# The rows of x by a DMA of their own instead of eight transposes, in a streamed eight-core block

## The chip, the cores and the metric

The kernel runs on the 8 cores of one Trainium2 chip. The metric is device time in microseconds (us) of the slowest core. The engines are named as the profile names them: PE is TensorE's matmul, PEld its weight load, DVE is VectorE, ACT is ScalarE, POOL is GpSimd, SP is SyncE, and a q behind a name is that engine's sequencer.

## What is computed

One residual block over x, 1024 frames of 1024 channels, all in float32:

```
xn   = rmsnorm(x, norm_mix_g)
proj = xn @ w_in                       # h, gate b, gate c, v: 512 columns each
y    = [ b * causal_conv3(c * h) , causal_pool(v; windows 2, 4, 8, 16) @ pool_w * scale ]
x    = x + y @ w_out
hid  = square(relu(rmsnorm(x, norm_mlp_g) @ w_ff1))    # 4096 wide
x    = x + hid @ w_ff2
out  = rmsnorm(x, norm_final_g)
```

## The kernel before

**Tiling.** Each core has 128 frames (one partition each) and 16 frames of look-back, the halo. All 8 cores read all the weights. The weights are cut into 78 pieces (PIECES, line 66), of one, two or four blocks of 128 rows by 512 columns; a block is 256 KB. Their order is the order of the work: v and the first part of h mixed, then h, c, b, the out projection, and then the MLP in eight chunks of 512 hidden channels, ff1 of a chunk ahead of ff2 of the chunk before. The names V_END, H_END, C_END, B_END, OUT_END, FF1_END and FF2_END are the numbers of the last pieces of these parts; V_END is 5, H_END 8.

**The stream.** SyncE issues the weights' transfers one after the other into a ring of 32 raw blocks (line 316, load). It waits only for the ring's places to come free. All loads use its one queue, so what is issued first is served first. The order at the start is written out by hand (lines 326 to 340): the head with the first block, two pieces, the rest of x transposed, pieces 3 to 6, the halo's rows twice, pieces 7 to 9, the pool map, the halo's bands, and the rest.

**The split.** The matmuls run in float32r, three for each block: high times high, and two with a low part. ScalarE copies each raw piece to its high part (split_hi, line 399), VectorE subtracts that from the raw piece for the low part (split_lo, line 518). Both go through the pieces in order, and everything else that they do (evictions, squares, the convolution) stands at a fixed place between two pieces. TensorE does the same (loop at line 895): products of a piece wait for its high part, and from the third pass or the second on for its low part.

**The activations.** x comes transposed (channels on partitions) from the host, since the matmuls need it so. x_t(k) is its block k in SBUF. The frames with their channels side by side, the tile x_rows, are needed too: ScalarE squares and sums them for the first norm (line 435), whose result is first used when v is evicted (line 447), and the residual is added to them. Before the change they are made on the chip: ahead of piece V_END + 1 TensorE transposes the eight blocks into two PSUM banks (line 901), VectorE copies each bank to SBUF behind its split of piece V_END + 1 (line 591), and ScalarE's square waits for both copies behind its split of piece V_END + 2. The identity for the transposes is made by GpSimd at the start, and TensorE's wait for it stands at line 899; later transposes (the halo's gates at line 868, the products z and b, the stream at line 882, the hidden) use it as well.

**The end.** The last pieces of ff2 are halved by columns (lines 776 to 813), so that the residual and the last norm can begin on the first half; what is behind the last matmul is a short chain over VectorE and ScalarE and two stores.

Of the kernel before, what the change touches and what calls it, by code (L numbers as in the profile page):

```python
# [8 lines left out]
P = 128  # L9
SEQ = 1024  # L10
D = 1024
D_FF = 4 * D
T = SEQ // CORES
# [9 lines left out]
KB = D // P  # L23
JB = WIDE // P
NH = D // WIDE
# [98 lines left out]
BANK_U, BANK_POOL, BANK_HALO_T, BANK_Z, BANK_B = 2, 3, 4, 5, 6  # L124
BANK_OUT = (0, 2)
BANK_XT2 = (4, 7, 1, 3)
BANK_ROWS = (1, 2)
BANK_FF1 = (5, 6)
BANK_HID = (4, 7)
BANK_FF2 = (1, 3)  # L130
# [30 lines left out]
def build(nc):  # L161
# [3 lines left out]
    def dram(name, shape, kind="ExternalInput"):  # L165
        return nc.dram_tensor(name, shape, F32, kind=kind).ap()

    head_in = dram("head", [P, HEAD])
    x_t_rest_in = dram("x_t_rest", [P, REST])
    halo_in = dram("x_halo", [HALO, D])  # L170
    map_in = dram("pool_map_head", [P, GROUPS * P + GROUPS * HALO])
    halo_bands_in = dram("halo_bands", [2 * HALO, GROUPS * T])
# [3 lines left out]
    with ExitStack() as ctx:  # L176
# [3 lines left out]
        def sem(name):  # L180
            return ctx.enter_context(nc.semaphore(name))
# [8 lines left out]
        x = sb("x_rows", [P, D])  # L190
# [4 lines left out]
        ident = sb("ident", [P, P])  # L195
# [24 lines left out]
        psum = [ctx.enter_context(nc.psum_tensor(f"bank{b}", [P, WIDE], F32)) for b in range(8)]  # L220

        x_t_rest_landed = sem("x_t_rest_landed")
        rows_transposed, x_ready = sem("rows_transposed"), sem("x_ready")
        halo_landed, halo_bands_landed = sem("halo_landed"), sem("halo_bands_landed")
        pool_map_landed, gain_ready, stored = sem("pool_map_landed"), sem("gain_ready"), sem("stored")
        raw_landed = [sem(f"raw_landed{s}") for s in range(LANDINGS)]
# [41 lines left out]
        def wide(n):  # L268
            return slice(n * WIDE, (n + 1) * WIDE)
# [19 lines left out]
        def x_t(k):  # L289
            at = REST + SMALL + k * T if k < PAIR else (k - PAIR) * T  # L290
            return front_and_raw[:, at:at + T]
# [23 lines left out]
        @block.sync  # L315
        def _(sp):
            def load(t):
                group = TRANSFERS[t]
                freed = freed_by(group.stop - 1, RAW_BLOCKS)
                if t >= LANDINGS:  # L320
                    freed = max(freed, TRANSFERS[t - LANDINGS].stop)
                if freed:
                    sp.wait_ge(w_lo_ready, freed)
                sp.dma_start(raw[:, in_raw(group.start, group.stop)], source(group)).then_inc(raw_landed[t % LANDINGS], 16)  # L324

            sp.dma_start(front_and_raw[:, REST:FRONT + WIDE], head_in).then_inc(raw_landed[0], 16)
            load(1)
            load(2)
            sp.dma_start(front_and_raw[:, 0:REST], x_t_rest_in).then_inc(x_t_rest_landed, 16)
            for n in range(3, V_END + 2):  # L330
                load(n)
            for i in range(2):

                sp.dma_start(halo[i * HALO:(i + 1) * HALO, :], halo_in).then_inc(halo_landed, 16)
            for n in range(V_END + 2, H_END + 2):
                load(n)
            sp.dma_start(pool_map_head[:, :], map_in).then_inc(pool_map_landed, 16)
            sp.dma_start(halo_bands[:, :], halo_bands_in).then_inc(halo_bands_landed, 16)
            for t in range(H_END + 2, len(TRANSFERS)):
                load(t)  # L340
            for i, at in enumerate(QUARTERS):
                sp.wait_ge(scaled, i + 1)
                sp.dma_start(out[:, at], result[:, at]).then_inc(stored, 16)
            sp.wait_ge(stored, 16 * (1 + len(QUARTERS)))
# [50 lines left out]
        def _(act):  # L395
# [35 lines left out]
            for n in range(V_END + 1, len(PIECES)):  # L431
                split_hi(n)
                if n == V_END + 2:
                    act.wait_ge(x_ready, NH)
                    nc.scalar.activation(squares, x[:, :], ACT.Square, accum_out=sumsq[:, 0:1]).then_inc(squared, 1)
                if n == V_END + 3:
                    act.wait_ge(halo_landed, 32)
# [79 lines left out]
        def _(dve):  # L517
# [63 lines left out]
            for n in range(V_END + 1, len(PIECES)):  # L581
                split_lo(n)
                if n == FF1_END[CHUNKS - 1] + 6:
# [1 line left out]
                    dve.wait_ge(piece_done, FF2_END[CHUNKS - 3][1] + 1)  # L585
                    nc.vector.scalar_tensor_tensor(x[:, wide(1)], psum[BANK_FF2[1]][:, :], inv_mean[:, 2:3],
                                                   x[:, wide(1)], ALU.mult, ALU.add).then_inc(all_but_last_added, 1)
                if n == V_END + 1:
                    for half in range(NH):
                        dve.wait_ge(rows_transposed, half + 1)  # L590
                        nc.vector.tensor_copy(x[:, wide(half)], psum[BANK_ROWS[half]][:, :]).then_inc(x_ready, 1)
                if n == H_END:
                    dve.wait_ge(squared, 2)
                    nc.vector.tensor_scalar(meansq[:, 0:2], sumsq[:, 0:2], 1.0 / D, EPS, ALU.mult,
# [109 lines left out]
        def _(pe):  # L704
# [162 lines left out]

            def transpose_halo_gates():

                pe.wait_ge(c_halo_ready, 1)  # L870
                pe.wait_ge(h_ready, 2)
                for i, src in enumerate((h_halo, c_halo)):
                    for j in range(JB):
                        last = nc.tensor.transpose(halo_gates[:, i * JB + j, :], src[:, j * P:(j + 1) * P],  # L874
                                                   ident[0:2 * HALO, 0:2 * HALO])
                last.then_inc(halo_gates_transposed, 1)
# [17 lines left out]

            for n in range(2, len(PIECES)):
                p = PIECES[n]
                if n == V_END + 1:

                    pe.wait_ge(ident_ready, 1)
                    for k in range(KB):  # L900
                        done = nc.tensor.transpose(psum[BANK_ROWS[k // JB]][:, k % JB * P:(k % JB + 1) * P], x_t(k),  # L901
                                                   ident[:, :])
                        if k % JB == JB - 1:
                            done.then_inc(rows_transposed, 1)
                if p.kind == "ff1" and p.k0 == 0 and p.c >= 2:
                    pe.wait_ge(hid_ready, p.c - 1)
                if n == V_END + 1:
                    pe.wait_ge(xt_ready, KB)
                if n == B_END + 1:
                    products(n, transpose_b, 8).then_inc(piece_done, 1)  # L910
                elif n == OUT_END[1]:
                    products(n, lambda: transpose_stream(0), 6).then_inc(piece_done, 1)
                elif n == OUT_END[1] + 1:
                    products(n, lambda: transpose_stream(1), 6).then_inc(piece_done, 1)
                elif p.kind == "ff2" and p.c == CHUNKS - 2 and p.n == 1:
                    quarters_of(n).then_inc(piece_done, 1)
                elif n >= LAST_PIECES.start:
                    if n == LAST_PIECES.start:
                        last_products()
                elif p.kind in BANK_HALO:  # L920
                    products(n)
                    halo_products(n).then_inc(piece_done, 1)
                else:
                    products(n).then_inc(piece_done, 1)
                if n == H_END + 1:
                    pool_sums()
                if n == C_END:
                    pool_maps()
                if n == B_END - 1:
                    transpose_halo_gates()  # L930
                    pe.wait_ge(z_ready, 1)
                    transpose_blocks(BANK_Z, z_sb, z_transposed)
                for c in range(CHUNKS):
                    if n == FF1_END[c] + TRANSPOSE_LAG[c]:
                        transpose_hidden(c)
# [65 lines left out]
```

## Time and profile before

| | us |
|---|---|
| median of 3 runs | 160.81 |
| lowest and highest | 160.54, 160.89 |
| the profiled execution's own time | 160.35 |
| its span on the slowest core (5) | 158.6 |
| spans of cores 0 to 7 | 158.4, 158.6, 158.4, 157.9, 158.5, 158.6, 158.3, 158.5 |
| granted TensorE clock of cores 0 to 7 | 0.987, 0.989, 0.995, 0.994, 0.994, 0.985, 0.994, 0.993 |

The profiled execution is one run of the eight cores with the hardware profiler on. Its span goes from the first to the last instruction of a core; its own time is 1.75 us longer. Most rows are of core 5. Cores have the same program, and differ in their data and in when their transfers land.

### The profile page before, as it was taken

How to read it: one execution, taken by the hardware profiler on the slowest of the kernel's cores; microseconds unless marked ns; L12 is line 12 of the kernel's file. 1: busy time of each engine (PE TensorE's matmuls, PEld its weight loads, DVE VectorE, ACT ScalarE, POOL GpSimd, SP SyncE). 2: the span in 40 equal slices, each digit the busy share in tenths (PEclk: the TensorE clock that was granted, in tenths of full speed). 3: DMA queues.
4: the chain of work that ended last, by engine and by line, in shares of the span. 5: the costliest groups of instructions: out<-in, count | busy, mean ns of one | idle time of the engine just before them, and what ended most of it. 6: DMA issues, size and time to landing. Idle time of an engine off the chain costs nothing.

```text
span 158.6 us, 2632 instructions; the slowest of 8 cores (157.9 to 158.6 us)
## 1 busy us (share of the span) xinstructions
PE 148.8 (94%) x712; PEld 123.0 (78%) x712; DVE 126.7 (80%) x151; ACT 118.0 (74%) x152; POOL 10.3 (6%) x25
## 2 busy tenths in 40 slices
PE   6988999999999999999999999999999999999920
PEld 6955888778888888788888888888888888889920
DVE  0647753869898989999995996979988987699952
ACT  3376539599898939598959969599779877879331
POOL 4282004000000000000000000000000000000020
PEclk9999999999999999999999999999999999999985
DMA  4899999999999999999999999999999999995003
GB/s 152 224 306 328 330 318 341 370 324 343 341 339 335 331 347 347 339 331 353 285 316 341 337 341 331 357 341 335 322 366 331 342 337 340 333 297 209 0 0 132
DMA packets 9485, 47.94 MB, mean 302 GB/s; under 512 B 1088, under 2 KB 1344, under 8 KB 5632
## 3 DMA queue, kind: packets, MB, share of 16 engines
q1 hardware_dynamic: 9328, 47.52, 89.7%
q10 hardware_dynamic: 144, 0.26, 0.4%
q8 instruction: 6, 0.10, 0.2%
q14 instruction: 7, 0.06, 0.1%
HBM read 47.25 MB, written 0.52 MB: 301 GB/s over the span
## 4 chain that ended last, share of the span: by engine, by line
PE 87%; DMA 6%; ACT 1%; DVE 1%; SPq 1%; issue 1%; DVEq 0%; ACTq 0%
PE bank L772 71%; DMA raw<-weights 6%; PE bank L787 3%; PE bank L820 3%; PE bank L823 3%; PE bank L829 3%; PE bank L854 1%; PE bank L857 1%; ACT w_hi L405 1%; PE bank L865 1%; PE bank L885 1%; PE bank L901 1%; SPq L324 1%; PE bank L874 0%; ACT mixer L503 0%
## 5 line engine op out<-in xcount | busy, mean ns | idle before, releaser
L522 DVE TENSOR_TENSOR w_lo<-raw,w_hi 128x1024 fp32r<-128x1024 f32 (+2 forms) x78 | 102.8, 1357 | 17.5 <-ACT w_hi L405 16.4
L405 ACT ACTIVATE w_hi<-raw 128x1024 fp32r<-128x1024 f32 (+2 forms) x78 | 87.6, 1161 | 15.1 <-DMA raw<-weights 12.3
L772 PE MATMUL bank<-w_hi,xt_hi 128*128 128x512 f32 x96 | 30.0, 405 | 1.2 <-ACT w_hi L405 1.2
L772 PE MATMUL bank<-w_lo,xt_hi 128*128 128x512 f32 x96 | 29.1, 394 | 0.2 <-DVE w_lo L522 0.2
L772 PE MATMUL bank<-w_hi,xt_lo 128*128 128x512 f32 x96 | 28.6, 391 | 0.0
L772 PEld LDWEIGHTS bank<-w_lo,xt_hi 128*128 128x128 f32 x96 | 17.8, 189 | 5.4 <-issue 1.8
L772 PE MATMUL bank<-w_lo,left_hi 128*128 128x512 f32 x72 | 21.8, 391 | 0.0
L772 PE MATMUL bank<-w_hi,left_hi 128*128 128x512 f32 x72 | 21.7, 392 | 0.0
L772 PE MATMUL bank<-w_hi,left_lo 128*128 128x512 f32 x72 | 21.7, 391 | 0.0
L772 PEld LDWEIGHTS bank<-w_hi,xt_hi 128*128 128x128 f32 x96 | 17.3, 190 | 5.0 <-issue 2.0
L772 PEld LDWEIGHTS bank<-w_hi,xt_lo 128*128 128x128 f32 x96 | 18.0, 188 | 4.0
L772 PEld LDWEIGHTS bank<-w_hi,left_lo 128*128 128x128 f32 x72 | 13.4, 188 | 2.8
L772 PEld LDWEIGHTS bank<-w_lo,left_hi 128*128 128x128 f32 x72 | 13.4, 188 | 2.8
L772 PEld LDWEIGHTS bank<-w_hi,left_hi 128*128 128x128 f32 x72 | 13.3, 188 | 2.6
L391 POOL TENSOR_TENSOR mixer<-x_rows,mixer 128x512 f32<-128x512 f32 x1 | 1.3, 1294 | 122.6 <-DVE x_rows L667 122.6
L490 ACT ACTIVATE mixer<-bank 128x512 f32<-128x512 f32 x8 | 4.7, 591 | 5.2 <-PE bank L772 5.2
L820 PE MATMUL bank<-w_hi,halo_t 128*128 128x512 f32 x24 | 7.3, 392 | 0.0
L823 PE MATMUL bank<-w_lo,halo_t 128*128 128x512 f32 x24 | 7.3, 390 | 0.0
L835 PE MATMUL bank<-ones 128*128 128x128 f32 x24 | 5.5, 427 | 1.5 <-DVE ones L567 1.5
L835 PEld LDWEIGHTS bank<-ones 128*128 128x128 f32 x24 | 5.2, 331 | 1.4 <-issue 1.4
L662 DVE TENSOR_TENSOR left_lo<-bank,left_hi 128x512 fp32r<-128x512 f32 x8 | 5.5, 685 | 0.4 <-ACT left_hi L497 0.4
L492 ACT ACTIVATE hid<-mixer 128x512 f32<-128x512 f32 x8 | 5.1, 634 | 0.7
(100 smaller groups left out, 103.4 us busy)
## 6 DMA issues: line engine op xcount, KB each, us to landing
raw<-weights SPq DMA_DIRECT2D x30, 1024.0 KB, 19.0
raw<-weights SPq DMA_DIRECT2D x26, 512.0 KB, 16.1
raw<-weights SPq DMA_DIRECT2D x3, 256.0 KB, 13.5
raw<-head SPq DMA_DIRECT2D x1, 480.0 KB, 3.2
raw<-x_t_rest SPq DMA_DIRECT2D x1, 384.0 KB, 7.5
pool_map_head_sb<-pool_map_head SPq DMA_DIRECT2D x1, 288.0 KB, 16.9
out<-mixer SPq DMA_DIRECT2D x2, 128.0 KB, 2.2
out<-mixer ACTq DMA_DIRECT2D x1, 256.0 KB, 2.3
```

What stands on the lines that cost most here:

```text
L324: sp.dma_start(raw[:, in_raw(group.start, group.stop)], source(group)).then_inc(raw_landed[t % LANDINGS], 16)
L405: nc.scalar.activation(w_hi[:, in_split(n)], raw[:, in_raw(n, n + 1)], ACT.Copy).then_inc(w_hi_ready, 1)
L490: nc.scalar.activation(relu[c % 2], psum[BANK_FF1[c % 2]][:, :], ACT.Relu).then_inc(relu_ready, 1)
L492: nc.scalar.activation(hid[:, c % 2, :], relu[c % 2], ACT.Square).then_inc(hid_ready, 1)
L522: nc.vector.tensor_tensor(w_lo[:, in_split(n)], raw[:, in_raw(n, n + 1)], w_hi[:, in_split(n)].bitcast(F32), ALU.subtract).then_inc(w_lo_r ...
L662: nc.vector.tensor_tensor(hid_lo[:, c % 2, :, :], by_block(psum[BANK_HID[c % 2]][:, :]), hid_hi[:, c % 2, :, :].bitcast(F32), ALU.subtract ...
L772: done = nc.tensor.matmul(target(p), stationary, moving, start=first and i == 0, stop=last and i == 3 * p.nk - 1)
L787: done = nc.tensor.matmul(psum[BANK_LAST[q]][:, 0:QUARTER], block_of(p, kk)[activations == "lo"], (w_lo if weights == "lo" else w_hi)[:, a ...
L820: nc.tensor.matmul(psum[BANK_HALO[p.kind]][:, :], halo_t[:, p.k0 + kk, :], w_hi[:, split_block(n, kk)], start=first and kk == 0, stop=False)
L823: done = nc.tensor.matmul(psum[BANK_HALO[p.kind]][:, :], halo_t[:, p.k0 + kk, :], w_lo[:, split_block(n, kk)], start=False, stop=last and ...
L829: last = nc.tensor.transpose(psum[bank][:, j * T:(j + 1) * T], src[:, j * P:(j + 1) * P], ident[:, :])
L835: nc.tensor.matmul(psum[BANK_WARM][:, 0:P], ones[:, :], ones[:, :], start=True, stop=True)
```

## The change

A new input holds the core's 128 rows of x. SyncE issues one transfer of them, 128 partitions of 4 KB, behind the load of piece 6 and ahead of the halo's rows. The transposes, the two copies and their semaphores and banks go. ScalarE's square waits for the landing. TensorE's wait for the identity moves into transpose_halo_gates, which is now the first user.

```diff
@@ SyncE
             for n in range(3, V_END + 2):
                 load(n)
+            sp.dma_start(x[:, :], x_in).then_inc(x_landed, 16)
             for i in range(2):
                 sp.dma_start(halo[i * HALO:(i + 1) * HALO, :], halo_in).then_inc(halo_landed, 16)
@@ ScalarE
                 if n == V_END + 2:
-                    act.wait_ge(x_ready, NH)
+                    act.wait_ge(x_landed, 16)
                     nc.scalar.activation(squares, x[:, :], ACT.Square, accum_out=sumsq[:, 0:1]).then_inc(squared, 1)
@@ VectorE
-                if n == V_END + 1:
-                    for half in range(NH):
-                        dve.wait_ge(rows_transposed, half + 1)
-                        nc.vector.tensor_copy(x[:, wide(half)], psum[BANK_ROWS[half]][:, :]).then_inc(x_ready, 1)
@@ TensorE
             def transpose_halo_gates():
+                pe.wait_ge(ident_ready, 1)
                 pe.wait_ge(c_halo_ready, 1)
...
-                if n == V_END + 1:
-                    pe.wait_ge(ident_ready, 1)
-                    for k in range(KB):
-                        done = nc.tensor.transpose(psum[BANK_ROWS[k // JB]][:, k % JB * P:(k % JB + 1) * P], x_t(k),
-                                                   ident[:, :])
-                        if k % JB == JB - 1:
-                            done.then_inc(rows_transposed, 1)
```

## Rows read from the trace of the kernel before

**Rows 1.** The page: engines' busy time, slices of the DMA engines, chain by engine.
```profile
PE 148.8 (94%) x712; PEld 123.0 (78%) x712; DVE 126.7 (80%) x151; ACT 118.0 (74%) x152; POOL 10.3 (6%) x25
DMA  4899999999999999999999999999999999995003
GB/s 152 224 306 328 330 318 341 370 324 343 341 339 335 331 347 347 339 331 353 285 316 341 337 341 331 357 341 335 322 366 331 342 337 340 333 297 209 0 0 132
PE 87%; DMA 6%; ACT 1%; DVE 1%; SPq 1%; issue 1%; DVEq 0%; ACTq 0%
```

**Rows 2.** Stretches: busy of PE, PEld, DVE, ACT, POOL; clock, DMA share, GB/s.
```profile
20.00:40.00 20.00, 20.00 (x98) 16.28 (x97) 13.80 (x15) 15.27 (x17) 1.92 (x2) 1.00 0.99 339
120.00:145.00 25.00, 25.00 (x126) 20.99 (x125) 21.16 (x22) 20.66 (x25) 0.00 (x0) 1.00 0.99 326
```

**Rows 3.** The page's DMA issues: count, KB each, median us to landing.
```profile
raw<-weights SPq DMA_DIRECT2D x30, 1024.0 KB, 19.0
```

**Rows 4.** Waits of SyncE's queue: us in total, times, longest us.
```profile
SPq L323 <- DVE w_lo L522: 101.6, 46, 6.3
```

**Rows 5.** Chain that ended last, in order of time: start us, us, what.
```profile
20.87 0.87 PE bank L901 x8
```

**Rows 6.** Groups of instructions between 20 and 22.8 us.
```profile
L901 PE MATMUL bank<-ident,raw 128*128 128x128 f32 x8 | 1.0, 272 | 0.0
L591 DVE COPY x_rows<-bank 128x512 f32<-128x512 f32 x2 | 1.3, 686 | 1.8 <-PE bank L901 1.8
L435 ACT ACTIVATE mixer<-x_rows 128x1024 f32<-128x1024 f32 x1 | 1.1, 1062 | 2.6 <-DVE x_rows L591 2.6
```

**Rows 7.** Timeline, core 5: start us, us, engine, line, operation.
```profile
5.55 1.24 SPq L334 DMA_DIRECT2D halo_rows<-x_halo  x2
26.62 1.29 POOL L386 TENSOR_TENSOR bands_sb<-bands_sb,ident 128x512 f32<-128x512 f32 x1 [0.20 <-POOL bands_sb L382]
28.44 1.92 ACT L405 ACTIVATE w_hi<-raw 128x2048 fp32r<-128x2048 f32 x1 [0.61 <-DMA raw<-weights]
32.42 0.66 ACT L418 ACTIVATE v_halo<-bank,rstd 32x512 f32<-32x512 f32 x1
33.23 1.13 PE L854 MATMUL bank<-bands_sb,mixer 128*128 128x128 f32 x8
```

**Rows 8.** The transfer of core 5 issued at 19.6 us.
```profile
L324 SPq DMA_DIRECT2D raw<-weights x1: 328/328/328, 19.6 to 19.6; - x1
DMA to landing us min/median/max: 24.3/24.3/24.3
```

**Rows 9.** Timeline, core 5, around the eviction of b.
```profile
42.23 3.76 ACT L405 ACTIVATE w_hi<-raw 128x2048 fp32r<-128x2048 f32 x2
47.91 0.69 ACT L418 ACTIVATE mixer<-bank,rstd 128x512 f32<-128x512 f32 x1
49.47 0.60 PE L829 MATMUL bank<-ident,mixer 128*128 128x128 f32 x4
```

**Rows 10.** The transfer of core 1 issued at 125.3 us.
```profile
L324 SPq DMA_DIRECT2D raw<-weights x1: 327/327/327, 125.3 to 125.3; - x1
DMA to landing us min/median/max: 17.3/17.3/17.3
```

**Rows 11.** Timeline, core 1, 142 to 146 us.
```profile
142.74 1.06 ACT L405 ACTIVATE w_hi<-raw 128x1024 fp32r<-128x1024 f32 x1
143.97 1.23 DVE L522 TENSOR_TENSOR w_lo<-raw,w_hi 128x1024 fp32r<-128x1024 f32 x1 [0.46 <-ACT w_hi L405]
145.59 0.65 PE L787 MATMUL bank<-w_lo,left_hi 128*128 128x256 f32 x4
```

**Rows 12.** Timeline, core 6, 145 to 148 us.
```profile
145.12 1.06 ACT L405 ACTIVATE w_hi<-raw 128x1024 fp32r<-128x1024 f32 x1 [0.81 <-DMA raw<-weights]
146.35 1.23 DVE L522 TENSOR_TENSOR w_lo<-raw,w_hi 128x1024 fp32r<-128x1024 f32 x1 [0.25 <-ACT w_hi L405]
147.99 0.61 PE L772 MATMUL bank<-w_lo,left_hi 128*128 128x512 f32 x2
```

More of the change, by code:

```diff
@@ L126 @@
 BANK_XT2 = (4, 7, 1, 3)
-BANK_ROWS = (1, 2)
 BANK_FF1 = (5, 6)
@@ L169, in build @@
     x_t_rest_in = dram("x_t_rest", [P, REST])
+    x_in = dram("x_rows_in", [T, D])
     halo_in = dram("x_halo", [HALO, D])
@@ L222, in build @@
         x_t_rest_landed = sem("x_t_rest_landed")
-        rows_transposed, x_ready = sem("rows_transposed"), sem("x_ready")
+        x_landed = sem("x_landed")
         halo_landed, halo_bands_landed = sem("halo_landed"), sem("halo_bands_landed")
@@ L989 @@
         head, before = pool_constants(core)
-        in_maps.append({"x_halo": np.ascontiguousarray(halo),
+        in_maps.append({"x_rows_in": np.ascontiguousarray(rows), "x_halo": np.ascontiguousarray(halo),
                         "x_t_rest": np.ascontiguousarray(rows_by_partition(rows.T)[:, PAIR * T:]),
```

## The prediction

> **What bounds the kernel now.** I read the page first [rows 1]. TensorE is busy in 94% of the span, and the chain that ended last runs over TensorE for 87% of it, over a DMA for 6%. So a microsecond taken from TensorE's program looks like a microsecond gained. The line of the DMA engines under it says something else: they stand at nine tenths from the third slice to the 36th of 40. The table by stretch makes it sharper [rows 2]: from 20 to 40 us the sixteen DMA engines are busy for 0.99 of the time and move 339 GB/s, from 120 to 145 us again 0.99, and 326 GB/s. There is no hole in which another transfer could run. The issues show why [rows 3]: a transfer of 1 MB lands 19.0 us after it is issued; at some 330 GB/s that is over 5 MB standing in the queue. SyncE does wait for free places in the ring of raw weights, 101.6 us in 46 waits, the longest 6.3 us [rows 4], but the queue behind it never runs dry, so these waits don't set when a transfer lands. The landing of each transfer is given by the bytes ahead of it alone.
>
> So two streams run side by side: TensorE's program, and the weights. A piece of weights lands, ScalarE splits off the high part, VectorE the low part, and the matmuls read them. The chain of waits shows TensorE because the weights come just in time. The question is how much "just" is.
>
> **What goes.** The eight transposes are one piece of the chain, 0.87 us long [rows 5]; their group has 1.0 us of busy time, with overlaps, and no idle time before it [rows 6]. The two copies are 1.3 us of VectorE, which sat 1.8 us in front of them, and ScalarE sat 2.6 us for them before its square of the rows [rows 6]. 0.87 us is the largest gain that the transposes can give; the copies lie beside TensorE's work.
>
> **What comes.** One transfer of 128 x 4 KB, 0.524 MB, queued behind all of v and h's second piece, ahead of the halo rows and of all weights from h's third piece on. At 339 GB/s it is 1.55 us, at 326 GB/s 1.61 us [rows 2]; I take 1.56 us, as the early stretch is the longer one. A single slice of the page moves between 285 and 370 GB/s in the stream [rows 1], so 1.4 to 1.85 us are kept as ends for one landing's shift. Below nothing it can't be: no byte is taken out of the queue. All landings behind it are later by that, up to the last.
>
> The Trainium skill, HBM Reference, Specifications (TRN2), gives about 358 GB/s to each core while both cores of a pair stream. By that figure the transfer is an estimated 1.46 us; the trace's 326 to 339 GB/s [rows 2] lie below it, and the sum goes by them.
>
> The small items: SyncE issues one more DMA. The two halo transfers cost it 1.24 us together at 5.55 us [rows 7], so one costs some 0.6 us, at a time when landings are over 10 us behind the issues: hidden by the queue. The wait for the identity moves to the halo gates and is long satisfied there: nothing. GpSimd waits for the pool map's landing, its last band operation begins at 26.62 and takes 1.29 us [rows 7]; 1.56 us later that is 29.5 us against the pool sums at 33.23 us: hidden by 3.7 us. ScalarE's new wait for the rows stands behind the split of a piece that lands after them on the same queue: nothing.
>
> **Where TensorE's gain goes first.** Behind the transposes TensorE runs 0.87 us early. At 28.44 us ScalarE begins the split of the second piece of c, after 0.61 us of waiting for its landing; behind it stands the eviction of v, its second half 32.42 + 0.66 = 33.08 us, and TensorE's pool sums begin at 33.23 us [rows 7]. Now that split begins at 30.0 us and ends at 31.9 us, the two evictions take the next 1.2 us or so, and the pool sums can't begin before about 33.2 us. Of the 0.87 us nearly nothing is left; by this row the change is at zero at 33 us.
>
> **The middle.** The first out piece with k0 = 0 is issued at 19.6 us and lands 24.3 us later, at 43.9 us [rows 8]; ScalarE takes it as the second of two splits that end at 45.99 us, and the eviction of b ends at 48.60 us, 0.87 us ahead of its transposes at 49.47 us [rows 9]. 1.56 us later it ends at 50.16 us: TensorE stands some 0.7 us. Core by core this varies.
>
> **The end of the stream.** Here it is decided, as nothing behind gives time back. Core 1: the second transfer of chunk 6, half 1, is issued at 125.3 us and lands 17.3 us later, at 142.6 us [rows 10]. ScalarE starts on it at once, 142.74 to 143.80 us, VectorE waits for that, 143.97 to 145.20 us, and the matmul that reads the low part begins at 145.59 us [rows 11]. The cover is 145.59 - 145.20 = 0.39 us, less the 0.17 us that a hand-over takes (143.80 to 143.97), so 0.22 us. With the landing 1.56 us later TensorE is 1.56 - 0.22 = 1.34 us behind its schedule of before. Core 6: ScalarE waited 0.81 us for a landing and began at 145.12 us, VectorE 146.35 to 147.58 us, the matmul at 147.99 us [rows 12]: cover 0.41 - 0.17 = 0.24 us, delay 1.32 us. Nothing of TensorE's earlier gain or loss is added, since these landings don't hang on TensorE; the larger delay stands alone. The other cores have more cover at their tightest piece; I put them at 0.5 to 1.0 us. Core 1 stood at 158.6 us and was level with the slowest, so the span becomes about 159.9 us. The rest behind the last matmul is unchanged.
>
> **Sum.** Spans of 158.6 us go to 159.8 or 159.9 us; the profiled execution's own time, 160.35 us with 1.75 us around its span, to 161.6 us. The median of the runs, 160.81 us, stands 0.46 us above the profiled one; with +1.2 us (the landings of another execution scatter, so I take a tenth off the worst core's) I predict 162.0 us.
>
> **Rivals.** *The transfer is hidden.* Busy DMA engines needn't be full ones: if 0.5 MB more rode along, for instance because the engines wait on HBM latency for part of their 0.99, the landings at the end would move by less than the 0.22 us of cover, and the 0.87 us stays, as far as v's eviction lets it. That ends on the other side: 160.0 us. For it: the page's slices reach 366 and 370 GB/s [rows 1], so the engines can carry more than their mean for a while. Against it: 5 MB of backlog without a hole. It decides at a shift of 0.22 us; 5%. The Trainium skill, DMA: Bandwidth & Descriptors, rules for kernel authors, says to issue a DMA early and wait for it late so that its fixed cost is overlapped; followed to its end it gives this case. *Gain and loss cancel.* The shift wears off to 0.3 to 0.5 us by the end, or the gain dies at the eviction while the end is covered: 160.5 to 161.1 us, 6%. *The middle decides.* If the shift at the end is about 1 us, the stop at b's transposes (0.7 us) and the end agree, 161.5 us, 17%. *More than the shift.* The rows' transfer takes its upper end of 1.85 us, the tail's landings bunch, or the splits on ScalarE fall behind each other: 162.9 us or more, 6%. *The change doesn't do what it says:* the rows land too late and ScalarE stands. They lie ahead, in the queue, of the piece that it splits just before, so this has under 1%, and is in the last. The forecast itself (161.6 to 162.8 us) has 66%.
>
> **Numbers.** What a measurement of this kernel tells from no change is about 0.2%, 0.32 us. Faster 5%; within 0.32 us 6%, which is the case in which the two cancel; slower 89%. The range of 161.2 to 162.8 us takes in the forecast and the case of the middle and leaves out some 17% at both ends.
>
> **What would show it.** Right: the group of transposes gone, DVE's copies gone; the DMA engines at 0.99 as before, with 48.04 MB on the SP queue in place of 47.52; the last landings near 148.6 us; in the last 10 us the matmuls begin to wait for VectorE's low parts, which wait for ScalarE, which waits for the DMA, and the chain that ended last gets a larger DMA share; ScalarE no longer waits 2.6 us before the square; pool sums still near 33.2 us. Wrong: landings at the end within 0.3 us of before (then the transfer was hidden, and the time falls), or a rate over 345 GB/s in the second half. If the landings are 1.5 us late and the time isn't, my cover of 0.2 us was mis-sized. If the time rises with early landings, the cause is elsewhere, and TensorE's granted clock (1.00 in all stretches of [rows 2]) is the next thing to read.

## The result, and the profile after

The changed kernel took 163.41 us (median of 4 executions, 162.70 to 163.89) against 160.72 us for the kernel before in the same comparison: a ratio of 1.0156, 95% interval 1.0133 to 1.0180. It is slower, by 2.7 us where 1.2 us were forecast, and the time lies above the range. In three later comparisons the same kernel stood at 1.0078, 1.0084 and 1.0109 times the kernel before (experiments below). Ratios and the table of spans use only executions in which both dies ran alike; those in which one die showed a lower granted clock and ran longer are left out (four of the eight of e13).

The profiled execution took 163.39 us, with 1.8 us around a span of 161.6 us. The spans of its cores show first that the cores no longer agree; before they lay between 157.9 and 158.6 us.

```profile
core 0: 159.1 us, clock 0.995
...
core 4: 159.0 us, clock 0.990
core 5: 160.0 us, clock 0.993
core 6: 161.1 us, clock 0.988
core 7: 161.6 us, clock 0.991
```

The page of the changed kernel, core 7, with the lines that answer to [rows 1, 3], the queue's total, and the new issue:

```profile
PE 148.6 (92%) x704; PEld 121.1 (75%) x704; DVE 127.2 (79%) x149; ACT 118.5 (73%) x152; POOL 11.2 (7%) x25
DMA  4999999999999999999999999999999999992003
GB/s 129 245 296 328 332 326 353 357 329 351 345 351 318 343 347 355 335 359 308 322 318 325 345 339 335 361 349 322 317 325 350 338 337 351 335 285 103 6 0 130
q1 hardware_dynamic: 9472, 48.04, 89.1%
DMA 48%; PE 32%; DVE 6%; ACT 5%; issue 4%; SPq 2%; DVEq 0%; ACTq 0%
raw<-weights SPq DMA_DIRECT2D x30, 1024.0 KB, 19.9
x_rows<-x_rows_in SPq DMA_DIRECT2D x1, 512.0 KB, 13.4
```

The bytes are there (48.04 MB), the DMA engines are as full as before, and the chain that ended last has turned from 87% TensorE and 6% DMA to 32% and 48%: the kernel now waits for its weights. The table by stretch (columns as in [rows 2]) gives no slower stream and no lower clock on this core; 334 GB/s stand where 326 did, on core 7 before as on core 5:

```profile
20.00:40.00 20.00, 19.10 (x91) 15.46 (x90) 12.59 (x13) 14.80 (x17) 3.47 (x2) 1.00 1.00 343
120.00:145.00 25.00, 24.79 (x114) 19.89 (x113) 21.49 (x20) 20.64 (x25) 0.00 (x0) 1.00 1.00 334
```

ScalarE's square of the rows has lost its 2.6 us of waiting [rows 6]; its group between 0 and 50 us reads:

```profile
L436 ACT ACTIVATE mixer<-x_rows 128x1024 f32<-128x1024 f32 x1 | 1.0, 1042 | 0.0
```

The eviction of v, timeline of core 7 (answers to [rows 7]):

```profile
30.25 1.92 ACT L406 ACTIVATE w_hi<-raw 128x2048 fp32r<-128x2048 f32 x1 [2.56 <-DMA raw<-weights]
...
33.23 0.66 ACT L419 ACTIVATE v_halo<-bank,rstd 32x512 f32<-32x512 f32 x1
...
34.03 1.13 PE L851 MATMUL bank<-bands_sb,mixer 128*128 128x128 f32 x8 [0.90 <-ACT v_halo L419]
```

ScalarE stands 2.56 us for the landing (0.61 us on core 5 before, 0.34 us on core 7), the two evictions follow its split, and TensorE waits 0.90 us for them. The pool sums start at 34.03 us, not at 33.2 us; on core 7 before they started at 33.54 us. The early gain is gone here, and more than gone.

The end of the stream, timeline of core 7 (answers to [rows 11, 12]):

```profile
146.09 2.13 ACT L406 ACTIVATE w_hi<-raw 128x1024 fp32r<-128x1024 f32 x2 [1.52 <-DMA raw<-weights]
...
147.30 0.71 PE L784 MATMUL bank<-w_hi,left_hi 128*128 128x256 f32 x4 [0.67 <-ACT w_hi L406]
...
148.69 0.71 PE L784 MATMUL bank<-w_lo,left_hi 128*128 128x256 f32 x4 [0.21 <-DVE w_lo L523]
```

Read downwards: ScalarE waits for the DMA, TensorE for ScalarE's high part, then for VectorE's low part. The chain of waits gives the same pieces in a row, and ahead of them:

```profile
127.72 18.24 DMA raw<-weights
```

That transfer was issued at 127.7 us and landed 18.2 us later, at 146.0 us. The same transfer landed at 140.2 us on core 7 before, and at 142.6 us on core 1 [rows 10].

The last weights of all show how the cores part. The issues of the last two transfers on core 7, changed kernel:

```profile
L324 SPq DMA_DIRECT2D raw<-weights x2: 328/328/328, 133.4 to 135.6; - x2
DMA to landing us min/median/max: 15.1/15.9/16.7
```

and of the last one, same core, kernel before:

```profile
L324 SPq DMA_DIRECT2D raw<-weights x1: 328/328/328, 133.0 to 133.0; - x1
DMA to landing us min/median/max: 14.5/14.5/14.5
```

135.6 + 15.1 = 150.7 us against 133.0 + 14.5 = 147.5 us: 3.2 us later, where the bytes explain 1.56 us. On the eight cores together the last weights land at 149.06 us on average (148.2 to 150.7) against 147.38 us (147.0 to 147.5): the mean moved by 1.68 us, core 4 by 0.9 us, core 7 by 3.2 us. "Last landing" below always means this: the issue of the last weight transfer plus its time to landing.

How core 7's excess looks is read from stretches of 2 us at the end. Changed kernel, core 7:

```profile
145.00:147.00 2.00, 1.63 (x13) 1.38 (x12) 1.12 (x2) 0.91 (x1) 0.00 (x0) 1.00 0.49 176
147.00:149.00 2.00, 1.49 (x10) 1.35 (x11) 1.68 (x2) 1.81 (x3) 0.00 (x0) 1.00 0.17 66
149.00:151.00 2.00, 2.00 (x12) 1.69 (x11) 1.99 (x3) 1.82 (x3) 0.00 (x0) 1.00 0.04 16
```

and changed kernel, core 4:

```profile
145.00:147.00 2.00, 2.00 (x18) 1.96 (x18) 2.00 (x2) 1.36 (x2) 0.00 (x0) 1.00 0.66 219
147.00:149.00 2.00, 2.00 (x10) 1.67 (x9) 2.00 (x3) 1.90 (x3) 0.00 (x0) 1.00 0.04 16
```

The column before the last is the share of the sixteen DMA engines at work. On core 4 the queue is empty by 149 us. On core 7, from 147 to 149 us, 0.17 of them are still busy, and 0.04 after 149 us, which is no more than one engine of sixteen (1/16 = 0.06). A transfer counts as landed when the last engine has done its share. In the semaphore's steps of core 7's last transfer half of the engines had finished by 146.2 us (before: 145.8), all but one by 148.8 us (147.0), the last at 150.7 us (147.5). The typical engine was 0.4 us late, the last one 3.2 us. The Trainium skill, DMA: Bandwidth & Descriptors, Why a DMA increments its semaphore by 16 and not by 1, says that the engines of one transfer finish independently and that each adds its own step; the trace agrees, with 6.6 us between the first step (144.1 us) and the last.

That lag isn't made at the end. The transfer that core 7 issued at 38.2 us (before: 37.7 us) took, in the changed kernel and then in the kernel before:

```profile
DMA to landing us min/median/max: 20.6/20.6/20.6
DMA to landing us min/median/max: 17.8/17.8/17.8
```

It landed at 58.8 us in place of 55.5 us, already 3.3 us late, while its median engine was 0.9 us late. From there to the end each last step of core 7 comes 2.0 to 5.7 us later than before, its median engine 0.1 to 1.1 us.

**Where TensorE falls behind.** Much of TensorE's delay is made early, ahead of the pool sums. Core 6, timeline; the first line is of the kernel before, the others are of the changed kernel:

```profile
27.62 2.29 DVE L522 TENSOR_TENSOR w_lo<-raw,w_hi 128x2048 fp32r<-128x2048 f32 x1 [1.40 <-ACT w_hi L405]
...
28.16 1.29 POOL L387 TENSOR_TENSOR bands_sb<-bands_sb,ident 128x512 f32<-128x512 f32 x1 [0.20 <-POOL bands_sb L383]
28.21 3.39 DVE L523 TENSOR_TENSOR w_lo<-raw,w_hi 128x2048 fp32r<-128x2048 f32 x1 [2.66 <-ACT w_hi L406]
...
31.75 1.17 PE L769 MATMUL bank<-w_lo,xt_hi 128*128 128x512 f32 x4 [1.41 <-DVE w_lo L523]
```

Before, GpSimd's band operation ended at 27.67 us, 0.05 us behind the start of VectorE's split (start 26.39 us, 1.28 us long). Now the later landing of the pool map and the earlier VectorE put the two on top of each other, the split takes 3.39 us, and TensorE stands 1.41 us for the low part. Its pool sums begin at 34.94 us in place of 33.00 us. On the eight cores of the changed kernel the split takes 2.89 to 3.39 us on five (GpSimd 1.28 to 1.29 us), and on the other three GpSimd takes 3.09 to 3.37 us (the split 2.29 to 2.45 us): the one that starts second is stretched. In the kernel before the split takes 2.29 us on all eight.

Such a delay stays. On core 5 b's transposes began at 49.47 us before [rows 9], and the last transposes of the hidden at 141.23 us; in the changed kernel they begin 1.84 and 1.82 us later:

```profile
51.31 0.60 PE L826 MATMUL bank<-ident,mixer 128*128 128x128 f32 x4
143.05 0.60 PE L826 MATMUL bank<-ident,hid 128*128 128x128 f32 x4
```

TensorE's lateness against the profile of the kernel before, mean of the eight cores, at the first transposes of the hidden (near 69 us) and at the end of its last matmul:

| kernel | near 69 us | last matmul |
|---|---|---|
| change | 1.03 us | 1.71 us |
| change, e5 | 0.61 us | 1.13 us |
| change, e10 | 0.70 us | 0.83 us |
| e1, bytes alone | 0.68 us | 1.52 us |
| e3, bytes late | 0.03 us | 1.25 us |
| e2, no bytes | -0.75 us | -0.09 us |
| e9, before again | -0.03 us | 0.02 us |

In the changed kernel more than half of the mean delay is older than the end of the stream; the rest is added behind 100 us.

### The profile page after: what moved, and what is told of

It reads as the page before. It is cut to its first block, busy times and chain, and to the rows that moved or that the text cites. A ratio compares the mean times of both kernels' runs of the same rounds, so it can differ in the third digit from the quotient of the medians.

```text
span 161.6 us, 2613 instructions; the slowest of 8 cores (159.0 to 161.6 us)
## 1 busy us (share of the span) xinstructions
PE 148.6 (92%) x704; PEld 121.1 (75%) x704; DVE 127.2 (79%) x149; ACT 118.5 (73%) x152; POOL 11.2 (7%) x25
## 3 DMA queue, kind: packets, MB, share of 16 engines
q1 hardware_dynamic: 9472, 48.04, 89.1%
## 4 chain that ended last, share of the span: by engine, by line
DMA 48%; PE 32%; DVE 6%; ACT 5%; issue 4%; SPq 2%; DVEq 0%; ACTq 0%
DMA raw<-weights 48%; PE bank L769 28%; DVE w_lo L523 5%; ACT w_hi L406 3%; PE bank L784 2%; SPq L324 1%; PE bank L826 1%; ACT mixer L472 1%; PE bank L883 1%; ACT mixer L491 0%; ACT mixer L419 0%; ACT mixer L504 0%; ACT zt L468 0%; DVE x_rows L669 0%; DVE mixer L697 0%
## 5 line engine op out<-in xcount | busy, mean ns | idle before, releaser
L832 PE MATMUL bank<-ones 128*128 128x128 f32 x24 | 4.7, 381 | 1.5 <-DVE ones L568 1.5
L832 PEld LDWEIGHTS bank<-ones 128*128 128x128 f32 x24 | 4.5, 293 | 1.4 <-issue 1.4
## 6 DMA issues: line engine op xcount, KB each, us to landing
raw<-weights SPq DMA_DIRECT2D x3, 256.0 KB, 15.1
```

The costliest lines, as they stand in the source:

```text
L832: nc.tensor.matmul(psum[BANK_WARM][:, 0:P], ones[:, :], ones[:, :], start=True, stop=True)
```

## The experiments

Each ratio is against the kernel before in the same comparison, with its 95% interval. The first five carry the mechanism, the rest its size.

**e1: the bytes alone.** The kernel before, its transposes and copies kept, with the same transfer at the same place into a tile that nobody reads.

```
             for n in range(3, V_END + 2):
                 load(n)
+            sp.dma_start(spare[:, :], x_in).then_inc(spare_landed, 16)
```

> The kernel before with the 512 KB transfer at its place of the change, into a spare tile that nobody reads; transposes and copies stay. Theory S (the bytes move every landing behind them by about 1.6 us on the mean, and the end waits for the slowest core's last landings): slower than before by 2 to 3 us, as the change itself, 162.7 to 163.7 us. Rival M (the loss comes from what was moved, the wait of the square and the freed VectorE): within 0.3 us of before. Rival H (a core's TensorE time adds to it): 0.87 us above the changed kernel, 164.2 us.

162.20 us, 1.0100 (1.0074 to 1.0125); last landings 149.20 us on average (148.1 to 150.2). Nothing of the change but its bytes is needed for the loss.

**e2: the change without its bytes.** The transposes and copies gone, the rows of x filled by GpSimd.

```
-            sp.dma_start(x[:, :], x_in).then_inc(x_landed, 16)
+            nc.gpsimd.memset(x[:, :], 1.0).then_inc(x_landed, 1)
```

> The changed kernel without its transfer: GpSimd fills the rows of x with 1.0 before they are needed, so the norm of the mixer and the residual are of another x; all later work is there. Theory S: the 0.87 us of TensorE are nearly lost again at the eviction of v, which stands behind the landing of the second piece of c; the time is 0.0 to 0.4 us under before, 160.3 to 160.7 us. Rival T (TensorE bound throughout): 0.8 to 0.9 us under before, 159.9 us.

160.71 us, 1.0002 (0.9987 to 1.0016). The time didn't fall. The prediction let TensorE's 0.87 us die at the eviction of v. Without the shift it didn't: on core 1 the pool sums begin at 32.59 us without a wait, and TensorE kept 0.80 us to its end.

```profile
32.59 1.13 PE L851 MATMUL bank<-bands_sb,mixer 128*128 128x128 f32 x8
```

Yet the slowest core, which sets the time, is core 5, and it loses its lead near 140 us: ScalarE stands for a landing, and TensorE then for what ScalarE and VectorE deliver late. Timeline of core 5, same kernel:

```profile
136.46 1.06 ACT L406 ACTIVATE w_hi<-raw 128x1024 fp32r<-128x1024 f32 x1 [0.80 <-DMA raw<-weights]
...
140.30 0.70 PE L769 MATMUL bank<-w_hi,left_hi 128*128 128x512 f32 x2 [0.54 <-ACT left_hi L498]
...
141.22 0.71 PE L769 MATMUL bank<-w_lo,left_hi 128*128 128x512 f32 x2 [0.22 <-DVE w_lo L523]
```

Over all executions the mean span of the eight cores fell by 0.40 us (158.48 to 158.08), that of the slowest by 0.15 us (158.90 to 158.75, medians), and the time around the span rose from 1.73 to 1.96 us, as it did in e7, which has the same fill by GpSimd (1.9 us). So TensorE's gain was real up to the end of the stream, where the landings took most of it (table above), and the slowest core's span passed on 0.15 us of it.

**e3: the same bytes late.** As e1, but ahead of transfer 40 of the 60.

```
             for t in range(H_END + 2, len(TRANSFERS)):
+                if t == 40:
+                    sp.dma_start(spare[:, :], x_in).then_inc(spare_landed, 16)
                 load(t)
```

> The kernel before with the 512 KB transfer into a spare tile put ahead of transfer 40 of 60, so that landings move only from some 119 us on. Theory S (only the landings at the end count): 2 to 3 us above before, as with the transfer in front. Rival E (the loss is made early, at the evictions of v and b, at 33 to 50 us): under 1 us above before, since the first 119 us are untouched. The last landings on the mean of the cores 1.6 us later than the 147.4 us of before in both.

162.36 us, 1.0106 (1.0083 to 1.0128). The landings ahead of it are as before, the last ones 149.05 us on average. The evictions of v and b and the split at 28 us are left alone here, and the mean span is 159.58 us, against 159.67 us in e1. So later landings near the end of the stream are enough for the whole loss of e1. It doesn't follow that the changed kernel makes all of its delay there (table above). Nearly equal spans with and without the early delay say that the two don't add up.

**e4: the same bytes behind the last weights.**

```
             for t in range(H_END + 2, len(TRANSFERS)):
                 load(t)
+            sp.dma_start(spare[:, :], x_in).then_inc(spare_landed, 16)
```

> The kernel before with the 512 KB transfer into a spare tile behind the last weights. No landing of a weight has these bytes ahead of it. Theory S: within 0.3 us of before. Rival C (in the kernel before the DMA engines that are behind catch up at the end, because the others have run out of work; now the others have more): 0.3 to 1.0 us above before, with last weight landings that scatter more over the cores than the 147.0 to 147.5 us of before.

160.89 us, 1.0013 (0.9999 to 1.0027), last weights 147.38 us as before. The DMA, its issue and its landing cost nothing that can be told; what costs is its place ahead of weights.

**e7: the changed kernel, its transfer sent to a spare tile,** the rows filled as in e2.

```
             for n in range(3, V_END + 2):
                 load(n)
-            sp.dma_start(x[:, :], x_in).then_inc(x_landed, 16)
+            sp.dma_start(spare[:, :], x_in).then_inc(spare_landed, 16)
```

> The changed kernel with its transfer landing in a spare tile that nobody reads, and the rows of x filled with 1.0 by GpSimd, so that the square waits for no landing; the norm of the mixer and the residual are of another x. Theory S: 1.0% over before. Theory W with the square's wait for the landing as its cause: 1.0% here, 1.6% in the changed kernel beside it. Theory W with the missing transposes and copies as its cause: 1.6% here too.

162.60 us, 1.0089 (1.0055 to 1.0122). With the bytes in the stream, taking the transposes away is worth nothing that can be told: the mean span is 159.72 us, in e1, on another chip, 159.67 us. On one chip and in one comparison, e13 and e14 below say the same (162.36 and 162.27 us).

**e5, e10, e13: the change again,** without an edit, on two chips.

> The changed kernel once more, beside the others of this call. The transfer alone made 1.6 us of the 2.7 us that the change showed. If the transfer is all (theory S), this run comes out at 1.0% over before, as the transfer alone. If the change costs more than its bytes (theory W: something that was moved or taken away costs 1 us on top), it stays at 1.4 to 1.7% over before.

> The changed kernel a third time. It stood at 1.56% over before in the first measurement and at 0.78% in the second, on another chip. Theory S with the scatter of landings as the second term: between the two, 0.7 to 1.6%, with the last landing of the slowest core 2 us or more behind 147.4 us and the mean of the cores 1.5 to 1.8 us behind.

> The changed kernel a fourth time, beside its bytes alone on the same chip. Theory S with scatter: the two agree within 0.3%, and both lie 0.7 to 1.6% over before. Theory W (the change costs something beside its bytes): the changed kernel is 0.4% or more above the bytes alone. Theory G (the 0.87 us of TensorE come through): the changed kernel is 0.4% or more below them.

e5: 162.12 us, 1.0078 (1.0048 to 1.0108). e10: 162.08 us, 1.0084 (1.0063 to 1.0105). e13: 1.0109 (1.0055 to 1.0162), in a comparison in which all kernels were slower, the kernel before at 163.58 us. The bytes alone in that same comparison, **e14**:

> The kernel before with the 512 KB transfer into a spare tile, once more. Theory S: 0.8 to 1.2% over before, with the last landings 1.6 us behind on the mean of the cores.

1.0102 (1.0062 to 1.0142). Again the change is its bytes. Why the first comparison gave 1.0156 is seen in the spans, over all executions of each:

| kernel | executions | mean core | slowest core, median | fastest core, median |
|---|---|---|---|---|
| before (beside e5) | 23 | 158.49 | 159.10 | 157.90 |
| change, first | 4 | 159.83 | 161.65 | 158.80 |
| change, e5 | 10 | 159.51 | 160.40 | 158.60 |
| change, e10 | 6 | 159.64 | 160.35 | 159.00 |
| e1, bytes alone | 6 | 159.67 | 160.45 | 158.95 |

The mean core is delayed alike in the four lower rows, by 1.0 to 1.3 us. The first comparison differs in its slowest core, 1.25 us above that of e5; it was core 7, 4, 5 and 4 in its four executions. From the mean to the slowest core it is 1.8 us there, 0.6 us in the kernel before, and 0.7 to 0.9 us in e5, e10 and e1.

**e9: the kernel before against itself.**

> The kernel before itself, for its profile on this chip and for what the measurement makes of no change. Both theories: within 0.2% of before. If the last landings scatter over the cores by more than the 0.5 us of the profile shown (147.0 to 147.5 us), the scatter belongs to the execution and not to the change.

160.67 us, 0.9992 (0.9972 to 1.0011). Last landings again 147.38 us on average.

**e6, e8, e15 to e18: other amounts and forms.** e6 sends 1 MB (two transfers), e8 256 KB as 128 rows of 2 KB, e15 512 KB as two transfers with rows of 2 KB, e16 and e18 256 KB as 64 rows of 4 KB, e17 64 KB as 16 rows; all as e1 otherwise.

```
e6   for i in range(2): sp.dma_start(spare[:, i * D:(i + 1) * D], x_in)
e8   sp.dma_start(spare[:, 0:WIDE], x_in[:, 0:WIDE])
e15  for i in range(NH): sp.dma_start(spare[:, wide(i)], x_in[:, wide(i)])
e16  sp.dma_start(spare[0:P // 2, :], x_in[0:P // 2, :])
e17  sp.dma_start(spare[0:16, :], x_in[0:16, :])
```

> The kernel before with two transfers of 512 KB into a spare tile at the place of the change; nothing else is altered. Theory S: twice the shift; as before has hardly any cover, the time goes up by 1.6 us for the first and by another 1.6 to 1.8 us for the second: 2.0 to 2.2% over before. If before has much cover on most cores and only scatter costs (rival V), the second costs as little as the scatter: 1.3% over before.

> The kernel before with a transfer of 256 KB (half of the columns of the rows) into a spare tile at the place of the change. Theory S: half the shift of landings, 0.8 us, less a cover of 0.2 us: 0.3 to 0.6% over before. A threshold instead of a slope (rival V) would leave it within 0.1% of before.

> The kernel before with the same 512 KB sent as two transfers of 128 rows of 2 KB. If a transfer costs by its bytes: as e14. If it costs by its packets (256 in place of 128), as the half transfer's landings suggested: landings 3 us later, and 2% over before.

> The kernel before with 64 of the 128 rows, 4 KB each (256 KB). By bytes and by packets alike half the shift, 0.8 us at the landings, and 0.3 to 0.6% over before. If it stands at 1.5 us again, the shift has a fixed part that depends on neither.

> The kernel before with 16 of the rows (64 KB, one packet of 4 KB for each DMA engine) sent into the spare tile at the place of the change. By bytes: landings 0.2 us later, and 0 to 0.15% over before. With a fixed price of a transfer in that place: 0.4% or more.

> The kernel before with 64 of the rows (256 KB) once more. By bytes: landings 0.8 us later on the mean, 0.3 to 0.6% over before. With a fixed price: 0.7 to 1.1% over before, near the whole transfer.

| kernel | more bytes | ratio | mean last landing, against 147.38 us |
|---|---|---|---|
| e17 | 64 KB | 1.0040 (1.0010 to 1.0070) | +0.27 us |
| e8 | 256 KB | 1.0053 (1.0028 to 1.0078) | +1.5 us |
| e18 | 256 KB | 1.0096 (1.0069 to 1.0123) | +1.2 us |
| e16 | 256 KB | 1.0109 (1.0070 to 1.0147) | beside 163.58 us: at 150.9 us, e14 at 151.7 us |
| e1 | 512 KB | 1.0100 (1.0074 to 1.0125) | +1.8 us |
| e15 | 512 KB | 1.0114 (1.0085 to 1.0142) | beside 163.58 us: at 151.8 us, e14 at 151.7 us |
| e6 | 1 MB | 1.0163 (1.0123 to 1.0203) | +3.2 us |

More bytes cost more, but not in proportion. By bytes over rate the four amounts would be worth 0.12%, 0.49%, 0.97% and 1.94%; half the bytes cost between half and all of the whole's loss, and twice the bytes 1.6 times what e1 cost. The form of the rows makes no difference that shows (e15 beside e14). The intervals of the times alone don't tell whether a small transfer costs more than its bytes; the landings do. Averaged over the 52 weight transfers behind the place and over the eight cores, they are 0.5 us later than before with 64 KB (e17), 1.3 and 1.5 us with 256 KB (e18, e8), 1.4, 1.5, 1.8 and 1.9 us with 512 KB (e10, e5, e1 and the first profile of the change), and 3.1 us with 1 MB (e6). By bytes over rate it would be 0.2, 0.8, 1.56 and 3.1 us; the kernel before against itself (e9) differs by 0.03 us. So 64 and 256 KB push the stream back by roughly twice what their bytes explain, from the first transfers behind the place on. No run tells why.

**e11, e12: finer pieces at the tail.** If the tail waits on landing, split, split, matmul, then pieces of one block for chunk 6, half 1, and chunk 7, half 0, should give cover back; the transfers stay as they are. e11 is the kernel before with it, e12 the change.

```
-    return [Piece("ff2", c, n, k0, 2) for n in range(NH) for k0 in range(0, JB, 2)]
+    single = {(CHUNKS - 2, 1), (CHUNKS - 1, 0)}
+    return [Piece("ff2", c, n, k0, 1 if (c, n) in single else 2) for n in range(NH)
+            for k0 in range(0, JB, 1 if (c, n) in single else 2)]
```

> The kernel before with the weights of the second half of chunk 6 and the first half of chunk 7 split as single blocks, out of the same transfers of 512 KB. From a landing to the end of VectorE's low part it takes 0.61 + 0.17 + 0.69 us for one block, in place of 1.06 + 0.17 + 1.22 us for two, so the cover at the end grows from 0.2 to about 1.1 us. Theory S: 0 to 0.3% faster than before, since only the executions in which a late landing shows can gain. A rival in which the split costs more than it saves (fixed times of twice as many instructions on ScalarE and VectorE): 0.2% slower.

> The changed kernel with the same finer split at the end. Theory S: about 0.9 us of the 1.3 to 2.7 us come back: 0.2 to 0.8% over before, and clearly under the changed kernel beside it. If the loss were made in the middle (at the evictions of v and b), nothing would come back.

e11: 162.41 us, 1.0119 (1.0082 to 1.0157); e12: 162.42 us, 1.0104 (1.0074 to 1.0133). A miss on both. In e11 VectorE, busy for 21.16 of 25 us at the end of the kernel before [rows 2], now runs without a pause where the cover should have come from (timeline of VectorE, core 5):

```profile
142.19 0.68 DVE L524 TENSOR_TENSOR w_lo<-raw,w_hi 128x512 fp32r<-128x512 f32 x1
142.98 0.69 DVE L664 TENSOR_TENSOR left_lo<-bank,left_hi 128x512 fp32r<-128x512 f32 x1
143.59 6.67 DVE L524 TENSOR_TENSOR w_lo<-raw,w_hi 128x512 fp32r<-128x512 f32 x10
```

The slowest spans of e11 are those of the kernel before (159.1 to 159.5 us), so in the span nothing was won or lost; its loss lies around the span, 2.9 to 4.7 us in place of 1.7, which no run explains. In e12 the time around the span is 1.8 us again, and the slowest core stands at 160.65 us (median), in e10, the change without the finer pieces, at 160.35 us: nothing came back. No version tried beats the kernel before.

## Why the prediction was wrong

**What bounds the kernel: right.** The kernel was read as bound by its stream of weights although the chain showed TensorE at 87%. e1, e3 and e4 show it: the same 512 KB cost 1.0% and 1.1% ahead of weights and nothing that can be told behind them.

**The transfer's price: right on the mean.** 1.56 us were forecast for all landings behind it; the last landings moved by 1.68 us on average in the changed profile, 1.1 to 1.3 us in e10 and e5, 1.8 us in e1. The ends of 1.4 to 1.85 us for one landing's shift did not hold for one core: 0.9 us on core 4, 3.2 us on core 7. The reason given for 1.56 us, that the early stretch is the longer one, doesn't hold (20 us against 25 us in [rows 2]); between 1.55 and 1.61 us it changes nothing.

**TensorE's gain: partly wrong.** The step said that v's eviction takes it, and that the change is at zero at 33 us. With the shift more than the gain goes: the pool sums begin 0.2 to 1.9 us later than before on the eight cores, 0.9 us on the mean. On core 7 it is the eviction (34.03 us, 0.90 us of waiting, since that core's landing let ScalarE go only at 30.25 us). On cores 0, 1, 2, 4 and 6 TensorE first stands 0.9 to 1.4 us at 31 us for a low part that GpSimd's band operation has stretched; the step didn't look at that wait. Without the shift the gain lives on (e2), and what takes most of it is the end of the stream.

**The middle: half right.** b's transposes stood about 1.0 us late on core 7 (forecast 0.7), and the end came on top. e3 has no delay in the middle and the same time, so the middle isn't needed for the loss. But it wasn't small: b's transposes stood 1.84 us late on core 5, 1.6 us on core 1 and 2.0 us on core 6, and core 5 had no further delay behind it. One more issue and the moved wait cost nothing: e4 has the transfer and its issue, e2 the moved wait, and neither a loss that can be told. GpSimd's bands were counted as hidden by 3.7 us, against the pool sums alone. They ended in time (31.14 us on core 7, 2.9 us ahead of them, though the last took 3.15 us where 1.29 us were counted), but met VectorE's split on the way, and that cost TensorE up to 1.4 us early on.

**The end of the stream: the failed step.** The prediction took the shift as the same on every core, took the smallest cover that one profile showed (0.22 us), got 1.34 us for the worst core, and then took "a tenth off the worst core's" because the landings of another execution scatter. In the first comparison, the sign of that correction was wrong and its size too. The time is that of the slowest of eight cores, and each core's last landing is that of its slowest DMA engine, so a core or an engine that lags beyond the rest lengthens the time. Measured in the changed profile: the mean landing +1.68 us, the worst core's +3.2 us, its span 158.5 to 161.6 us, +3.1 us in place of +1.2 us. TensorE on core 7 stood 1.0 us behind the kernel before from 50 us on, and 1.73, 2.54 and 3.05 us after three waits in its last 13 us. Core 1, from whose row the 1.34 us came, was 1.55 us late already at the pool sums and 1.9 us at its last matmul; core 6, forecast at 1.32 us, was 2.7 us late, 2.0 us of them from b's transposes on. On core 7 the mechanism (landing, ScalarE, VectorE, TensorE) is the one forecast; the term for the worst core was mis-sized, and that a core can come to the end already late, as core 6 did, was left out. "The tail's landings bunch" stood among the rivals with 6% for all that could exceed the shift; the first comparison showed landings on core 7 that exceed the shift, though from 50 us on and not at the tail alone, and the case deserved more, as all eight cores had to be free of it.

**What the size of the first comparison is not.** Three more comparisons of the same kernel gave 1.0078 to 1.0109, a delay of 1.2 to 1.8 us, at or above the 1.2 us forecast. That two of them come out at the forecast is in part luck, since the delay before 33 us wasn't in it. The intervals of the first (from 1.0133) and of e5 and e10 (to 1.0108) don't meet. The extra 1.25 us of the slowest core came on three different cores in four executions and was absent on other occasions, so it can't be put down to the edit. That it belongs to the chip or the occasion is argued, not shown: the kernel before, run beside it, showed nothing of it at 160.72 us.

**Open.** What makes one DMA engine of one core fall behind, and why that is worse with 0.5 MB more in the queue, is not settled; the engines' own order wasn't changed in any run. Nor is the price of small transfers (e17, e8, e16, e18). What the early collision of GpSimd and VectorE costs in time was not run by itself; e3, without it, is as slow as e1, with it. In the comparison in which all kernels took 1.7% more, the stream itself was slower: from 20 to 140 us cores 0, 3 and 6 moved 333 or 334 GB/s in e13 and e14, against 337 to 340 GB/s in e1, in the change and before. Why, and why the same chip in the next comparison was fast again, is open.

## What to carry to other kernels

Before trading an engine's work for a transfer, ask whether the queue has a hole: at a DMA share of 0.99 with microseconds of backlog, every byte ahead of needed data is paid by all landings behind it, while the engine's gain is only worth what the slowest core can pass on. Ask too which instructions of other engines the later landing moves, and what they then meet: here GpSimd's work, far off the path, slid under VectorE's split. TensorE, busy without a pause, doesn't make good a delay: what it lost at 31 us it still lacked at the end. A chain that names TensorE doesn't say that TensorE is the bound; look at how much cover the matmuls have over the landings. And for a kernel on eight cores forecast the worst core, not the mean: where landings scatter by a microsecond, the range is opened upwards by it. The four comparisons of one kernel here lie between 1.0078 and 1.0156.

## What the runs showed of the hardware

- In one saturated queue the engines of a transfer finish far apart: on core 7 of the changed kernel 6.6 us lay between the first and the last step of its last transfer, on the same core before 3.5 us. The stretch from 120 to 145 us moved no fewer bytes (334 GB/s, 326 GB/s before), so a core's rate doesn't tell when its data is complete. On the eight cores of the kernel before it is 3.2 to 4.7 us.
- One fixed kernel can have another level on another occasion: the kernel before took 160.68 to 160.91 us in five comparisons and 163.58 us in one, on the chip that gave 160.91 us the next time. Two kernels traced in the slow comparison (e13, e14) moved 333 to 334 GB/s in the stream, against 337 to 340 GB/s elsewhere.
- The Trainium skill, DMA: Bandwidth & Descriptors, Rules for kernel authors, advises an early issue and a late wait, so that a transfer's fixed cost overlaps. e4 agrees for that cost (1.0013 for the whole transfer behind the weights); the bytes themselves were paid in full, however early the issue (e1, 1.0100, though nothing there reads the rows).
- VectorE's subtraction with two inputs in SBUF and GpSimd's, run on top of each other, held each other up: 2.29 us and 1.29 us alone, and together up to 3.39 us for VectorE where GpSimd had begun first (cores 0, 1, 2, 4 and 6 of the changed kernel) and up to 3.37 us for GpSimd where VectorE had (cores 3, 5 and 7).
